# Adding gated expert rows into token sums in memory by accumulating transfers, in place of fetching and merging them

## The edit

The gates are computed on VectorE during block 0 instead of in the tail and stored to a small table in memory. For each block GpSimd gathers the 128 slots' gate rows (64 bytes each), waits for them, and copies the block's column to slot_gate; ScalarE's eviction of the block's result multiplies by it. The residual rows are stored to two arrays, token_sums0 and token_sums1 (the two halves of the width, 512 x 512 each). For each block GpSimd adds the gated rows to them by two indirect accumulating transfers. A slot of nobody has an id over the bound and is left out. At the end SyncE loads the sums, half 0 when the last block's half 0 is added, then half 1; ScalarE squares each half, VectorE does the final product. expert_rows, its stores, the eight fetches and the eight merges are gone.

```diff
-    y_dram = nc.dram_tensor("expert_rows", (SLOTS, D), F32, kind="Internal").ap()
-    y_blocks = y_dram.rearrange("(b p) d -> b p d", p=P)
+
+    sums = [nc.dram_tensor(f"token_sums{h}", (SEQ, N), F32, kind="Internal").ap() for h in range(2)]
+    gate_dram = nc.dram_tensor("token_gates", (SEQ, NE), F32, kind="Internal").ap()
...
+        gates = flat["tc"][:, D:D + TT * NE].rearrange("p (t e) -> p t e", e=NE)
+        gate_rows = flat["tc"][:, D + TT * NE:D + TT * NE + 2 * NE].rearrange("p (b e) -> p b e", e=NE)
+        slot_gate = flat["tc"][:, D + TT * NE + 2 * NE:D + TT * NE + 2 * NE + 2]
...
-            for half in range(2):
-                sp.wait_ge(s("y_last"), half + 1)
-                sp.dma_start(y_blocks[NE - 1][:, half * N:(half + 1) * N],
-                             y_last[:, half * N:(half + 1) * N]).then_inc(s("y_last_stored"), 16)
...
+            for h in range(2):
+                sp.wait_ge(s(f"summed{h}"), 16)
+                for t in range(TT):
+                    sp.dma_start(m_rows[:, t, h * N:(h + 1) * N],
+                                 sums[h][t * P:(t + 1) * P, :]).then_inc(s(f"half_in{t}" if h else f"tile_in{t}"), 16)
...
             for t in range(TT):
+                pool.wait_ge(s("x_mid"), t + 1)
+                for h in range(2):
+                    pool.dma_start(sums[h][t * P:(t + 1) * P, :], m_rows[:, t, h * N:(h + 1) * N]).then_inc(s("rows_stored"), 16)
                 store_h2(t)
...
-            def store(b, n):
-
-                pool.wait_ge(s("y_made"), n + 1)
-                pool.dma_start(y_blocks[b], y_out).then_inc(s("y_stored"), 16)
+            def add_rows(h, tokens_at, rows, arrived):
+
+                nc.gpsimd.indirect_dma_start(out=sums[h][:, :], out_offset=bass.IndirectOffsetOnAxis(ap=tokens_at, axis=0),
+                                             in_=rows[:, h * N:(h + 1) * N], in_offset=None, bounds_check=SEQ - 1,
+                                             oob_is_err=False, compute_op=ADD).then_inc(s(arrived), 16)
+
+            def add_block(b):
+                pool.wait_ge(s("y_made"), b + 1)
+                if b:
+
+                    pool.wait_ge(s("y_stored"), 32 * b)
+                for h in range(2):
+                    add_rows(h, table[:, b:b + 1], y_out, "y_stored")
+
+            def gates_of(b):
+
+                if b >= 2:
+                    pool.wait_ge(s("y_made"), b - 1)
+                nc.gpsimd.indirect_dma_start(out=gate_rows[:, b % 2, :], out_offset=None, in_=gate_dram[:, :],
+                                             in_offset=bass.IndirectOffsetOnAxis(ap=table[:, b:b + 1], axis=0),
+                                             bounds_check=SEQ - 1, oob_is_err=False).then_inc(s("gates_in"), 16)
+                pool.wait_ge(s("gates_in"), 16 * (b + 1))
+                nc.gpsimd.tensor_copy(slot_gate[:, b % 2:b % 2 + 1], gate_rows[:, b % 2, b:b + 1]).then_inc(s("slot_gate"), 1)
...
             load_block(2, table[:, 2:3])
             load_block(3, table[:, 3:4])
+            pool.wait_ge(s("gates"), 1)
+            pool.dma_start(gate_dram.rearrange("(t p) e -> p t e", p=P), gates).then_inc(s("tables_set"), 16)
+            pool.wait_ge(s("tables_set"), 16 * 3)
+            for b in range(2):
+                gates_of(b)
             for e in range(NE - 1):
                 if e + 4 < NE:
 
                     pool.wait_ge(s("sel_got"), e + 5)
                     load_block(e + 4, table[:, e + 4:e + 5])
-                store(e, e)
-
-            def fetch(k, source):
-
-                for t in range(TT):
-                    nc.gpsimd.indirect_dma_start(out=y_got[t][k], out_offset=None, in_=source,
-                                                 in_offset=bass.IndirectOffsetOnAxis(ap=pos_i[:, k, t:t + 1], axis=0)
-                                                 ).then_inc(s(f"y_got{t}{k}"), 16)
-
+                add_block(e)
+                if e + 2 < NE:
+                    gates_of(e + 2)
+
+            pool.wait_ge(s("y_stored"), 32 * (NE - 1))
+            for h in range(2):
+                pool.wait_ge(s("y_last"), h + 1)
+                add_rows(h, table[:, NE - 1:NE], y_last, f"summed{h}")
...
-                pool.wait_ge(lo_made, MIX_SUBS + 12 * NE - 4)
-                pool.wait_ge(s("y_stored"), 16 * (NE - 1))
-                fetch(0, y_dram[0:(NE - 1) * P, :])
-            pool.wait_ge(s("y_last_stored"), 32)
...
-            def y_of(n, subs, turn, first=False):
+            def y_of(n, odd, subs, turn, gated, first=False):
+
                 act.wait_ge(sub_used, 12 * turn + subs)
                 if not first:
-                    act.wait_ge(s("y_stored"), 16 * n)
-                nc.scalar.activation(y_out, ps[:, 2:4, :].rearrange("p a b -> p (a b)"), ACT.Copy).then_inc(s("y_made"), 1)
+                    act.wait_ge(s("y_stored"), 32 * n)
+                act.wait_ge(s("slot_gate"), gated)
+                nc.scalar.activation(y_out, ps[:, 2:4, :].rearrange("p a b -> p (a b)"), ACT.Copy,
+                                     scale=slot_gate[:, odd:odd + 1]).then_inc(s("y_made"), 1)
...
+                act.wait_ge(s("slot_gate"), NE)
+                nc.scalar.activation(y_last[:, half * N:(half + 1) * N], ps[:, 4 + half, :], ACT.Copy,
+                                     scale=slot_gate[:, 1:2]).then_inc(s("y_last"), 1)
 
...
+            def square_half(h, t):
+                if h:
+                    act.wait_ge(s(f"half_in{t}"), 16)
+                else:
+                    act.wait_ge(s(f"tile_in{t}"), 32)
+                if h or t:
+                    act.wait_ge(s("sq3"), TT * h + t)
+                nc.scalar.activation(flat["tb"][:, 0:N], m_rows[:, t, h * N:(h + 1) * N], ACT.Square,
+                                     accum_out=stat[:, 4 * h, t:t + 1]).then_inc(s("sq3"), 1)
...
+            for t in range(TT):
+                square_half(1, t)
+                act.wait_ge(s("sq3"), TT + t + 1)
+                act.wait_ge(s("half_mean"), 1)
                 nc.scalar.activation(stat[:, 6, t:t + 1], stat[:, 4, t:t + 1], ACT.Sqrt, scale=1.0 / D,
-                                     bias=eps_col[:, :]).then_inc(s("root3"), 1)
+                                     bias=stat[:, 1, t:t + 1]).then_inc(s("root3"), 1)
 
...
+            dve.wait_ge(s("soft_exp"), 2)
+            link(V.tensor_reduce(r1[:, 7, :], rt[:, 14, :, 0:NG], AX_X, ADD))
+            link(V.tensor_scalar(r1[:, 8, :], r1[:, 6, :], 1.0, None, ADD))
+            link(V.tensor_tensor(r1[:, 8, :], r1[:, 8, :], r1[:, 7, :], MUL))
+            link(V.reciprocal(r1[:, 9, :], r1[:, 8, :]))
+            link(V.tensor_tensor(r1[:, 10, :], r1[:, 9, :], r1[:, 6, :], MUL))
+            for k in range(2):
+                link(V.tensor_tensor(rt[:, k, :, :], rt[:, 10 + k, :, :], wide(r1[:, 9 + k, :], all_t, NE), MUL))
+            V.tensor_tensor(gates, rt[:, 0, :, :], rt[:, 1, :, :], ADD).then_inc(s("gates"), 1)
...
-            def merge(t):
-                o = m_rows[:, t, :]
-                dve.wait_ge(s("merged_first"), t + 1)
-                dve.wait_ge(s(f"y_got{t}1"), 16)
-                V.scalar_tensor_tensor(out=o, in0=y_got[t][1], scalar=r1[:, 3, t:t + 1], in1=o,
-                                       op0=MUL, op1=ADD).then_inc(s("merged"), 1)
-
             def final_of(t):
                 dve.wait_ge(s("root3"), t + 1)
                 link(V.reciprocal(stat[:, 7, t:t + 1], stat[:, 6, t:t + 1]))
-                V.scalar_tensor_tensor(out=y_got[t][0], in0=m_rows[:, t, :], scalar=stat[:, 7, t:t + 1], in1=final_row,
+                V.scalar_tensor_tensor(out=out_tile[t], in0=m_rows[:, t, :], scalar=stat[:, 7, t:t + 1], in1=final_row,
                                        op0=MUL, op1=MUL).then_inc(s("final_rows"), 1)
 
+            dve.wait_ge(s("sq3"), TT)
+            V.tensor_scalar(stat[:, 1, :], stat[:, 0, :], 1.0 / D, EPS, MUL, ADD).then_inc(s("half_mean"), 1)
             for t in range(TT):
-                merge(t)
-                if t:
-                    final_of(t - 1)
-            final_of(TT - 1)
+                final_of(t)
```

More of the change, by code:

```diff
@@ L35 @@
 EXTRAS = 7
-SLOTS = (NE + EXTRAS) * P
 BLOCKS = 32
@@ L185, in trunk @@
         y_last = flat["td"][:, 0:D]
-        y_got = [[raw[:, (MIX_CHUNKS + 6 * NE + t) % RAW_SLOTS, 2 * k:2 * k + 2, :].rearrange("p a b -> p (a b)") for k in range(2)] for t in range(TT)]
+        gates = flat["tc"][:, D:D + TT * NE].rearrange("p (t e) -> p t e", e=NE)
+        gate_rows = flat["tc"][:, D + TT * NE:D + TT * NE + 2 * NE].rearrange("p (b e) -> p b e", e=NE)
+        slot_gate = flat["tc"][:, D + TT * NE + 2 * NE:D + TT * NE + 2 * NE + 2]
+        out_tile = [raw[:, (MIX_CHUNKS + 6 * NE + t) % RAW_SLOTS, 0:2, :].rearrange("p a b -> p (a b)") for t in range(TT)]
         rt = sg[:, 1:3, :].rearrange("p a (b t e) -> p (a b) t e", t=TT, e=NE)
@@ L321, in _ @@
             for t in range(TT):
```

(101 more changed lines are left out.)

## The program it belongs to

```python
def hier_moe(h, ...):                       # t: 512 x 1024
    ...
    out = jnp.zeros_like(t)
    for e in range(N_EXPERTS):              # 16; each token has a nonzero gate for 2 of them
        hid = jax.nn.silu(t @ w1[e]) * (t @ w3[e])
        out = out + gate[:, e:e + 1] * (hid @ w2[e])
    return out

x = x + hier_moe(rmsnorm(x, norm2_g), ...)
return rmsnorm(x, final_g)                  # per row: x * rsqrt(mean(x * x) + eps) * g
```

## The kernel as it stood

| what | value |
|---|---|
| time of the profiled execution | 798.51 us |
| its span | 796.8 us |
| busy share of the span: PE, DVE, ACT, POOL | 96%, 72%, 57%, 6% |
| in 600 to 640 us (expert blocks): PE, DVE, ACT, POOL busy | 40.00, 37.86, 33.92, 4.37 us |
| same stretch: share of the DMA engines, traffic | 1.01, 401 GB/s |
| in 775 to 797 us (tail): PE, DVE, ACT, POOL busy | 0.00, 12.06, 6.07, 3.76 us |
| one small VectorE operation of the gate arithmetic (L1361 to L1372), from start to start | 0.20 us |
| ScalarE square of 128 x 1024, read of its sum, root | 1.06, 0.19, 0.29 us |
| VectorE merge or final product of 128 x 1024 | 1.28 us |

### Profiler output for the unedited kernel

How to read it: one execution, slowest core, us unless ns; L and a number is a source line. 1 busy time by engine, 2 the same in 40 slices (tenths; PEclk the granted TensorE clock), 3 DMA queues, 4 the chain that set the end, 5 groups by cost and what they waited for, 6 DMA issues and landing times.

```text
span 796.8 us, 9900 instructions
## 1 busy us (share of the span) xinstructions
PE 767.3 (96%) x3572; PEld 639.0 (80%) x3572; DVE 570.6 (72%) x696; ACT 450.5 (57%) x538; POOL 50.3 (6%) x73
## 2 busy tenths in 40 slices
PE   8999999999999999999999989999999999999970
PEld 7888888888888888888888878888888888888860
DVE  6526485235479746399166567999999999999985
ACT  7321244223455344656223465888888888888852
POOL 1000100000000000000001001011111111110031
PEclk9999999999999999999999999999999999999995
DMA  9713814233331332322336424999999999999955
GB/s 342 252 60 107 290 54 159 80 105 106 106 106 54 95 104 92 137 74 74 139 106 205 162 82 142 341 408 406 403 403 415 390 399 392 405 399 401 351 177 211
DMA packets 53426, 173.96 MB, mean 218 GB/s; under 512 B 4261, under 2 KB 6965, under 8 KB 46160
## 3 DMA queue, kind: packets, MB, share of 16 engines
q1 hardware_dynamic: 46208, 148.65, 50.2%
q0 software_dynamic: 7008, 24.81, 8.5%
q10 hardware_dynamic: 176, 0.05, 0.0%
HBM read 164.51 MB, written 16.27 MB: 227 GB/s over the span
## 4 chain that ended last, share of the span: by engine, by line
PE 94%; DMA 2%; DVE 2%; ACT 1%; issue 1%; POOL 0%; SPq 0%; POOLq 0%; DVEq 0%; ACTq 0%
PE ps L1428 30%; PE ps L1430 30%; PE ps L1429 29%; PE ps L1627 2%; PE ps L1600 1%; PE ps L1635 1%; PE ps L1477 1%; DMA raw<-expert_rows,pos_i 1%; DMA m<-in_x_dram 1%; DVE m L1407 0%; PE ps L1609 0%; DMA expert_rows<-td 0%; PE ps L1468 0%; ACT w_hi L560 0%; PE ps L1434 0%
## 5 line engine op out<-in xcount | busy, mean ns | idle before, releaser
L903 DVE TENSOR_TENSOR w_lo<-raw,w_hi 128x1024 fp32r<-128x1024 f32 (+1 forms) x275 | 327.9, 1219 | 179.0 <-ACT w_hi L560 172.6
L560 ACT ACTIVATE w_hi<-raw 128x1024 fp32r<-128x1024 f32 (+1 forms) x275 | 288.2, 1059 | 225.5 <-PE ps L1430 224.1
L1428 PE MATMUL ps<-w_hi,h_hi 128*128 128x512 f32 x448 | 178.1, 398 | 0.4 <-DVE h_lo L1274 0.3
L1430 PE MATMUL ps<-w_hi,h_lo 128*128 128x512 f32 x448 | 174.9, 390 | 0.0
L1428 PE MATMUL ps<-h_hi,w_hi 128*128 128x512 f32 x448 | 174.5, 389 | 0.0
L1429 PE MATMUL ps<-w_lo,h_hi 128*128 128x512 f32 x448 | 174.5, 389 | 0.0
L1429 PE MATMUL ps<-h_lo,w_hi 128*128 128x512 f32 x448 | 174.3, 389 | 0.0
L1430 PE MATMUL ps<-h_hi,w_lo 128*128 128x512 f32 x448 | 174.3, 389 | 0.0
L1430 PEld LDWEIGHTS ps<-w_hi,h_lo 128*128 128x128 f32 x448 | 84.1, 188 | 18.0
L1428 PEld LDWEIGHTS ps<-w_hi,h_hi 128*128 128x128 f32 x448 | 84.2, 188 | 17.5 <-DVE h_lo L1274 0.7
L1430 PEld LDWEIGHTS ps<-h_hi,w_lo 128*128 128x128 f32 x448 | 84.1, 188 | 17.6
(11 more groups left out here) (256 smaller groups left out, 558.0 us busy)
## 6 DMA issues: line engine op xcount, KB each, us to landing
raw<-in_moe_w_dram SPq DMA_DIRECT2D x96, 1024.0 KB, 7.6
raw<-in_w_in_dram SPq DMA_DIRECT2D x27, 1024.0 KB, 5.2
expert_rows<-tc POOLq DMA_DIRECT2D x15, 512.0 KB, 8.4
raw<-in_w_b_out_dram SPq DMA_DIRECT2D x4, 1024.0 KB, 4.9
raw<-in_w_o_dram SPq DMA_DIRECT2D x4, 1024.0 KB, 5.0
m<-in_x_dram SPq DMA_DIRECT2D x4, 512.0 KB, 4.9
raw<-in_w_a_out_dram SPq DMA_DIRECT2D x2, 1024.0 KB, 6.6
raw<-in_w_c_out_dram SPq DMA_DIRECT2D x2, 1024.0 KB, 5.0
```

What stands on the lines that cost most here:

```text
L560: nc.scalar.activation(w_hi[:, dst_slot, 0:cols_n, :], src, ACT.Copy).then_inc(hi_made, 1)
L903: V.tensor_tensor(w_lo[:, slot, 0:n, :], src, w_hi[:, slot, 0:n, :], SUB).then_inc(lo_made, 1)
L1428: T.matmul(o, a_hi, b_hi, start=start, stop=False)
L1430: return T.matmul(o, a_lo, b_hi, start=False, stop=stop)
```

## Expected

TensorE was taken to bound the expert blocks (turn 17.74 us) and a serial chain the tail; from a span of 796.8 us, 5 less in the tail against 0.5 in block 0 led to 794.2 us, 8 in 10 within 790 to 806.

## On the chip

New time over old: 1.0188, so slower.

The changed kernel takes 814.77 us, median of 4 runs (811.63 to 816.46), beside 798.52 us before. The ratio is 1.0188, 95% interval 1.0169 to 1.0208: it is 1.9% slower. The profiled execution took 815.48 us, its span is 813.7 us, against 796.8.

The account below looks back on a forecast made before the run.

Parts of the forecast that it names:

- accumulating transfers of only the filled slots: Expert blocks: replacing 512 KB result stores, they hardly grow traffic; added work costs only if another engine's chain outgrows a turn.
- The way to end slower that the forecast named: Expert blocks: late adds and gates make GpSimd's chain outgrow the turn, 19 us over some 13 turns, 809 us; slower: 0.27.
- The tail: After the last eviction, one chain where nothing hides: the span ends at 791 to 792 us, 5 less than before.
- The add's issue and landing: Tail: issue of an accumulate about 1 us, its landing 3.5 to 4, above the plain store's 3.1.
- The load of half a width: Tail: a load of a half takes about 2.5 us, four of them; first half tile there at about 781.
- From there to the first final product: Tail, after the first half tile arrives: half a square, its sum and a root, 1.1 us.
- The final products and the last store: End of the tail: four times reciprocal and final product, 5.8 us, then the store, 3.1 us.
- VectorE's arithmetic moved into block 0: Block 0: ten small VectorE operations, 2 us, move to where VectorE is nearly full; counted as 0.5 us.

## Review

### Why the prediction was wrong

**The step that failed: accumulating transfers of only the filled slots were taken to add hardly any traffic, and so were priced at nothing in the expert blocks.** The bytes indeed do not grow (memory reads fell from 164.5 to 158.9 MB and writes from 16.3 to 14.7 MB by the pages), and that was the wrong measure. The main cause of the outcome is that the accumulating transfers overload a part of the DMA engines. An adding packet of 2 KB took 176 ns, more than a plain one of 4 KB (159 ns), and a filled row needs two of them. A block's 64 or so filled rows sit at the front of its 128 slots. By packet times, an engine with 8 rows at the front carries 14.98 us of weights, 1.27 us of gathered rows and 2.82 us of adds in the time of one expert, 19.07 us; this time, the turn, was 19.05 us where it had been 17.73. That an engine serves 8 fixed rows is inferred from such sums, as the trace does not name the engines. With the add dropped from those transfers, and nothing else changed, the kernel took 796.28 us. With the adds kept and the filled slots spread over the partitions it took 799.33 us, with a turn of 17.73 us. The forecast looked at TensorE, which never rested before, and did not ask how much room the DMA engines had. They had next to none: storing each block twice in the kernel before cost 1.1 us a turn and took it to 810.84 us. A sign of it was the DMA share of 1.01 in the expert blocks, though no proof: the share was 1.0 with plain writes too, where the turn was 17.73 us.

**The way to end slower that the forecast named: near in size, wrong in mechanism.** It was that GpSimd's chain (adds, gate gather, wait, block gather) outgrows the turn, for 809 us. That this is near the 814.77 us measured is luck. GpSimd did carry that chain, and waited up to 10.2 us for gates. Its chain filled the turn in the early blocks, but from the eighth block's eviction on it was ready 3 us before each next one. Without the gate gathers and the waits for them the kernel still took 813.55 us. What ended last was the weight load, landing in 14.9 us where 7.6 had been usual: from 520 to 740 us ScalarE waited 30.7 us for weights in flight.

**The tail, forecast 5 us shorter: right in direction, 2.9 us measured.** The add's issue and landing were forecast at 4.5 to 5 us together and took 4.8. The load of half a width was forecast at 2.5 us and took 4.5, with others under way beside it. From there to the first final product 1.1 us were forecast and 2.1 passed. The final products and the last store took 8.5 us, where 8.9 were forecast. With plain writes in place of the adds the tail behind the last eviction's start was 4.8 us shorter: 19.15 us from the second half's eviction at 776.05 us to the span's end at 795.2, where it had been 23.95.

**Not forecast at all: the last two evictions, 7.3 us.** The fifteenth eviction waited 5.5 us for the add of the block before, because the eviction overwrites y_out, which that add reads. This add was issued late, at 764.7 us, as a GpSimd instruction of 5.3 us, and landed at 776.2. With spread slots the wait was 2.7 us, with plain writes 1.5. TensorE stood still meanwhile and its granted clock fell to the lower of its two levels, 1.2 GHz, for the first part of the last block, as the 0.53 in the windows of the changed kernel shows (length, PE busy, then PEld, DVE, ACT, POOL, granted clock, DMA share, GB/s):

```profile
774.00:780.00 6.00, 1.44 (x7) 0.86 (x6) 1.38 (x2) 3.47 (x4) 1.77 (x2) 0.90 0.08 19
780.00:786.00 6.00, 6.00 (x17) 4.78 (x18) 3.94 (x4) 3.06 (x4) 2.10 (x2) 0.53 0.33 40
```

That is the 2.0 us between the fifteenth and the next eviction; with spread slots and with plain writes, where the wait was short, that stretch took 11.4 us, and 11.3 before the change.

**VectorE's arithmetic moved into block 0, forecast at 0.5 us: no cost that can be told apart.** The first eviction came 2.3 us later, but it came 2.4 us later too in the kernel before with every block stored twice (520.32 us), which is unchanged up to there.

### What to carry to other kernels

Before traffic is added or reshaped, ask what the DMA engines have left, as one asks it of TensorE: with their share at 1.0 there may be nothing. The landing time of the loads beside it tells more than the share. Then sum packet times for the fullest engine, not bytes over all of them: with rows left out of an indirect transfer, it matters where the filled ones sit, and spreading them cost here two changed lists of numbers and gave back 15 us. An accumulating transfer is not a store that happens to add; price it by its packets (here 352 ns for the two halves of a row, where a plain write of them took 159).

### What the hardware showed that was not expected

- Adding packets: 2 KB in 176 ns, at every load and in every run with adds. Plain writes of the same rows went out as 4 KB packets of two rows each, in 159 ns (a row here is half the width, 2 KB); single plain 2 KB packets took 84 ns.
- Weight loads landed in 14.5 to 14.9 us in the three kernels whose turn grew, and in 7.3 to 8.1 us in the four whose turn did not. Traffic in GB/s doesn't tell them apart: 411 with the second store and 363 with the adds, against 394 before and 386 with the adds spread (640 to 680 us).
- In each profile of the changed program and its variants one transfer instruction of GpSimd near the end of the experts took 5.3 to 6.5 us where its like took 1 to 2.6. Here it is in the run with spread slots (timeline of GpSimd):

```profile
752.01 1.60 POOL L504 DMA_INDIRECT token_sums<-tc,table  x1 [7.59 <-ACT tc L841]
753.92 6.43 POOL L504 DMA_INDIRECT token_sums<-tc,table  x1 [0.30 <-issue]
760.66 1.79 POOL L520 DMA_INDIRECT tc<-token_gates,table  x1 [0.30 <-issue]
```

It delays the add that the fifteenth eviction waits for. In each of the five profiles a 16 KB packet on an instruction queue began 6 to 8 us ahead of it; the kernel before has one too, at 744.7 us. Whether that is its cause was not tried.
